# First loads of a hybrid encoder layer put in one written list on SyncE, with the norm weight folded into the split of K's weights

## The chip, the cores and the metric

The kernel runs on 8 cores of one Trainium2 chip. Each core has its own engines: TensorE (PE, with its weight load PEld), VectorE (DVE), ScalarE (ACT), GpSimd (POOL) and SyncE (SP), and 16 DMA engines which all queues of the core share. The cores exchange nothing; each computes 256 of the 2048 tokens. The metric is the device time in microseconds of the slowest core.

## The reference, cut to what matters

One layer of a hybrid encoder on x (2048 x 1024, float32):

```
h = rms_norm(x, norm1_w);  z = h @ w_in
o_A = gated linear attention, 4 heads (K 64, V 128), forget gate from a rank-16 projection
      (log_sigmoid(low @ w2 + b) / 16), then rms_norm per head and silu(r)
o_B = sliding-window attention, 8 query heads, 2 key heads, partial rotary, learned sinks
x = x + concat(o_A, o_B) @ w_out
x = x + (silu(conv(gate)) * conv(up)) @ w_down      # conv of width 3 over rms_norm(x) @ w_up, 2 x 2816 columns
out = rms_norm(x, final_norm_w)
```

The linear attention has a state that runs over all tokens, so a core needs a summary of the tokens before its own.

## The kernel before

Every product is made from float32r parts: an operand is split into a high part (ScalarE, a copy) and a low part (VectorE, raw minus high), and one block of 128 contraction rows costs three matmuls (helper `three`, lines 529 to 531). The weights of the own tokens and of the feed-forward part come as a stream of chunks of 512 KB (`CHUNKS`: sk, sv, sq0 to sq3, k0 and so on). SyncE issues their loads in order (L442) and waits for a slot; in the first part there are four slots, so chunk 4 waits until PE is done with chunk 0. Items `w_n` in the lists of ACT and DVE are the splits of chunk n (L902, L1197).

The first 225 us mix two jobs. The *prefix* job goes over 14 tiles of 128 earlier tokens: `cols_i` and `rows_i` split a tile in its two layouts (L912/L1213, and with the mean square L919/L922/L1217), `Ka_i`, `Kb_i` project K and the low-rank gate in two halves of the 1024 rows, `lowT`, `pre`, `ghi`, `glo`, `cum` turn that into the decay, and `KXa` to `KXd` add K^T X to four PSUM banks. The *own* job handles 384 tokens (own and window): `square0/1` (L976) and the PE item `rstd` (L593) give their mean square, `h0/h1` and `h_lo0/1` (L985, L1306) scale them by norm1 and split them, `sk`, `sv`, `sq0` and the rest project them, `rope` makes the angles, `levels`, `times`, `span` the attention inside the own block. Then `sums` (L1077, L1537), `S0`, `S1` make the state, and `intra0/1` the own contribution. After that come the output projection and 22 steps of the feed-forward part, and at the end the final norm: tile 1 of the output is stored in two pieces, then tile 0.

The order of the items on PE, ACT and DVE and of GpSimd's first loads is written out by hand in `ORDER`. An engine runs its list strictly in order; an item whose wait is not met holds up all behind it. K's weights (`wkl`, 1088 KB in four DMAs) are loaded by SyncE first, multiplied by norm1 in place on DVE (`wkln0` to `wkln3`, L1500), then split by ACT (L1100) and DVE (L1506). All else that the start needs is loaded by GpSimd in the order params, cols0, consts, own0, pos, rows0, own1, w2, window, masks, cols1, w_low, rows1 (own0 and own1 are the two halves of the own tokens, 768 KB each). SyncE begins the chunk stream only when rows0 has landed (`sp.wait_ge(sem("xr_load0"), 16)`).

The first load that waits for more than a slot is chunk 22 (out0): its place in memory is that of the own job, so SyncE waits for `all_freed("act")` and `all_freed("dve")`, that is, until every own step has been taken out of PSUM.

Of the kernel before, what the change touches and what calls it, by code (L numbers as in the profile page):

```python
# [120 lines left out]
ORDER = {  # L121
    "loads": """
        params cols0 consts own0 pos rows0 own1 w2 window masks cols1 w_low rows1
    """.split(),
    "pe": """
        Ka_0 Kb_0 rstd sk sv lowT_0 sq0 pre_0 sq1 rope_sk Ka_1 rope_sq0 low cum_0 Kb_1 sq2 lowT_1 KXa_0 KXc_0 pre_1
        rope_sq1 KXb_0 rope_sq2 KXd_0 sq3 Ka_2 cum_1 k0 KXc_1 Kb_2 KXb_1 KXa_1 KXd_1 lowT_2 score1_0 pre_2 Ka_3
        Kb_3 rope_sq3 cum_2 k1 lowT_3 KXa_2 pre_3 KXc_2 KXb_2 KXd_2 svT2 Ka_4 cum_3 svT0 Kb_4 score1_1 KXa_3 KXc_3
        KXb_3 lowT_4 KXd_3 pre_4 score0 q0 q1 Ka_5 cum_4 Kb_5 v0 lowT_5 KXa_4 pre_5 KXc_4 KXb_4 KXd_4 gk Ka_6 Kb_6
        cum_5 v2 v1 KXb_5 KXa_5 lowT_6 KXc_5 pre_6 KXd_5 r0 Ka_7 v3 Kb_7 cum_6 r1 KXa_6 lowT_7 KXc_6 pre_7 KXb_6  # L130
        KXd_6 Ka_8 rcol turn0 Kb_8 r2 cum_7 lowT_8 r3 pre_8 KXc_7 KXb_7 svT1 KXa_7 KXd_7 vA Ka_9 turn10 cum_8 Kb_9
        vB pv0 KXa_8 KXc_8 lowT_9 KXb_8 pre_9 KXd_8 turn11 Ka_10 Kb_10 cum_9 span0 KXb_9 KXc_9 KXa_9 KXd_9 lowT_10
        score2_0 pre_10 Ka_11 pv1 cum_10 Kb_11 span1 KXc_10 lowT_11 KXb_10 KXa_10 KXd_10 pre_11 score2_1 Ka_12
        Kb_12 cum_11 span2 span3 lowT_12 KXb_11 KXc_11 span4 pre_12 KXa_11 KXd_11 turn21 Ka_13 span5 Kb_13 span6
        cum_12 lowT_13 turn20 pre_13 KXa_12 vC pv2 KXb_12 cum_13 span7 KXc_12 KXb_13 KXd_12 span8 KXc_13 KXa_13
        KXd_13 intra0 S0 S1 intra1
    """.split(),
    "act": """
        wkl0 wkl1 cols_0 wkl2 wkl3 h0 square0 square1 w2 w_0 h1 w_1 rows_0 w_2 rstd Kb_0 sk w_3 sine lowT_0 cols_1
        gate_w pre_0 sq0 sq1 rows_1 w_4 ghi_0 cum_0 w_5 w_6 Kb_1 cols_2 sq2 lowT_1 pre_1 ghi_1 w_7 cum_1 rows_2  # L140
        cols_3 Kb_2 w_8 sq3 lowT_2 pre_2 ghi_2 rows_3 cum_2 Kb_3 lowT_3 cols_4 pre_3 ghi_3 svT2 cum_3 lowb svT0 w_9
        rows_4 Kb_4 lowT_4 cols_5 w_10 pre_4 rows_5 ghi_4 Kb_5 cum_4 w_11 cols_6 lowT_5 v0 pre_5 w_12 exp0 ghi_5 gk
        w_13 exp1 cum_5 v2 rows_6 Kb_6 w_14 v1 lowT_6 cols_7 w_15 pre_6 ghi_6 w_16 diff rows_7 v3 Kb_7 cols_8 cum_6
        w_17 lowT_7 pre_7 rcol ghi_7 rows_8 turn0 Kb_8 lowT_8 cum_7 cols_9 pre_8 ghi_8 vA svT1 levels0 turn10 cum_8
        rows_9 pv0 Kb_9 cols_10 lowT_9 vB pre_9 ghi_9 turn11 cum_9 levels1 rows_10 Kb_10 cols_11 w_18 lowT_10
        levels2 pre_10 ghi_10 rows_11 pv1 cum_10 Kb_11 cols_12 lowT_11 pre_11 ghi_11 rows_12 cum_11 Kb_12 exp2
        lowT_12 cols_13 levels3 pre_12 turn21 ghi_12 w_19 rows_13 Kb_13 cum_12 lowT_13 turn20 pre_13 w_20 ghi_13
        w_21 pv2 vC cum_13 silu sums w_22 w_23 S0 w_24 S1
    """.split(),
    "dve": """  # L150
        wkln0 wkl0 wkln1 wkln2 wkl1 wkln3 wkl2 wkl3 cols_0 h_lo0 rope w_0 h_lo1 w_1 rstd tables w_2 Kb_0 newton sv
        w_3 sine gate_w cols_1 rope_sk pre_0 w_4 glo_0 low rope_sq0 cum_0 Kb_1 rows_0 cols_2 w_5 rope_sq1 rope_sq2
        pre_1 w_6 glo_1 w_7 rows_1 cum_1 rows_2 Kb_2 k0 cols_3 score1_0 pre_2 glo_2 rope_sq3 Kb_3 cum_2 rows_3
        cols_4 pre_3 glo_3 k1 cum_3 w_8 q_first w_9 Kb_4 score1_1 rows_4 score0 cols_5 pre_4 glo_4 lowb q0 w_10
        rows_5 Kb_5 q1 cum_4 cols_6 w_11 pre_5 w_12 glo_5 gk norm0 cum_5 w_13 Kb_6 w_14 cols_7 pre_6 rows_6 w_15
        glo_6 w_16 r0 norm1 cum_6 Kb_7 cols_8 rows_7 r1 pre_7 w_17 glo_7 Kb_8 rows_8 cum_7 cols_9 r3 r2 pre_8
        levels0 glo_8 mult cum_8 levels1 Kb_9 times0 cols_10 pre_9 levels2 glo_9 rows_9 cum_9 span0 times1 Kb_10
        cols_11 score2_0 pre_10 rows_10 glo_10 w_18 times2 cum_10 Kb_11 cols_12 rows_11 span1 levels3 pre_11 glo_11
        score2_1 span2 Kb_12 cum_11 span3 norm2 span4 cols_13 times3 pre_12 glo_12 span5 rows_12 span6 Kb_13 cum_12
        rows_13 pre_13 w_19 glo_13 w_20 w_21 cum_13 span7 span8 sums w_22 w_23 w_24  # L160
# [4 lines left out]
def program(nc, t_in, out):  # L165
# [254 lines left out]

    with nc.Block() as block:
        @block.sync
        def _(sp):
            for q in range(KD // 2):
                sp.dma_start(wkl_raw[:, 2 * q:2 * q + 2], t_in["wkl"].rearrange("p (k n) -> p k n", k=KD)
                             [:, 2 * q:2 * q + 2]).then_inc(sem(f"wkl_load{q}"), 16)
# [1358 lines left out]
```

## Time and profile before

| | us |
|---|---|
| median of 3 runs | 477.12 (465.1 to 500.4) |
| the profiled execution | 464.73 |
| its span, slowest core (core 3) | 462.9 |
| spans of the eight cores | 456.4 to 462.9 |
| PE busy on core 3 | 427.1 |
| DVE, ACT, POOL busy on core 3 | 350.1, 281.1, 55.3 |

The span goes from the first to the last instruction of the core. The profiled execution's time is 1.8 us longer than the span; 0.4 us under the lowest of the three runs and 12.4 us under their median.

### The profile page before, as it was taken

Reading aid. Unit: us, or ns where it says so; the run is one execution under the profiler, and the core shown is the slowest. Engines: PE = TensorE matmul, PEld = TensorE weight load, DVE = VectorE, ACT = ScalarE, POOL = GpSimd, SP = SyncE. Lnnn points to the kernel's source line nnn. Section 1 sums busy time; section 2 is a strip of 40 time slices with the busy share of each in tenths; the row PEclk is TensorE's granted clock in tenths of the full one; section 3 lists DMA queues with packets and bytes.
Section 4 is the critical chain, followed back from the end, with each engine's and each line's share of the span. In section 5 each row is a group of like instructions: output and inputs, shape, how many; then the busy total and the mean of one; then the engine's idle time right before and its main releaser. Section 6 shows DMA issues by size and latency. Waiting matters only on the chain.

```text
span 462.9 us, 8201 instructions; the slowest of 8 cores (456.4 to 462.9 us)
## 1 busy us (share of the span) xinstructions
PE 427.1 (92%) x3146; PEld 396.1 (86%) x3146; DVE 350.1 (76%) x635; ACT 281.1 (61%) x500; POOL 55.3 (12%) x95
## 2 busy tenths in 40 slices
PE   0669999999999999898999999999999999999993
PEld 0559999889999896796988999999999999999992
DVE  3758795778685899878666878888788788788764
...
GB/s 217 252 268 168 62 181 137 137 182 118 118 177 181 138 92 92 93 45 2 183 270 104 308 121 185 183 188 183 185 183 184 183 182 184 183 182 193 36 0 91
DMA packets 19846, 71.44 MB, mean 154 GB/s; under 512 B 2259, under 2 KB 2403, under 8 KB 19808
## 3 DMA queue, kind: packets, MB, share of 16 engines
...
q0 software_dynamic: 4976, 18.42, 12.4%
...
q10 hardware_dynamic: 144, 0.20, 0.1%
...
## 4 chain that ended last, share of the span: by engine, by line
PE 74%; DVE 7%; DMA 7%; ACT 6%; issue 3%; POOL 2%; DVEq 0%; ACTq 0%; POOLq 0%
PE own_ps L529 8%; PE own_ps L530 8%; PE own_ps L531 8%; PE kx_ps L529 7%; PE kx_ps L531 7%; PE kx_ps L530 7%; DMA x_rows_raw<-in_x_rows 5%; PE r_ps L529 4%; PE a_ps L529 4%; PE r_ps L531 4%; PE r_ps L530 4%; PE a_ps L531 4%; PE a_ps L530 4%; DMA w_raw<-in_stream 2%; PE own_ps L676 1%
## 5 line engine op out<-in xcount | busy, mean ns | idle before, releaser
L1197 DVE TENSOR_TENSOR w_split<-w_raw,w_split 128x1024 fp32r<-128x1024 f32 x96 | 116.8, 1218 | 9.4 <-ACT w_split L902 9.3
L902 ACT ACTIVATE w_split<-w_raw 128x1024 fp32r<-128x1024 f32 x96 | 100.3, 1047 | 6.2 <-DMA w_raw<-in_stream 6.1
L529 PE MATMUL own_ps<-h_hi,w_split 128*128 128x258 f32 (+1 forms) x320 | 92.9, 290 | 4.7 <-DVE w_split L1197 4.2
L530 PE MATMUL own_ps<-h_lo,w_split 128*128 128x258 f32 (+1 forms) x320 | 92.3, 288 | 0.0
L531 PE MATMUL own_ps<-h_hi,w_split 128*128 128x258 f32 (+1 forms) x320 | 92.2, 288 | 0.0
L529 PEld LDWEIGHTS own_ps<-h_hi,w_split 128*128 128x128 f32 x320 | 61.3, 192 | 6.3 <-DVE w_split L1197 4.8
L530 PEld LDWEIGHTS own_ps<-h_lo,w_split 128*128 128x128 f32 x320 | 61.3, 191 | 0.4
L531 PEld LDWEIGHTS own_ps<-h_hi,w_split 128*128 128x128 f32 x320 | 61.1, 191 | 0.0
L529 PE MATMUL kx_ps<-kd_hi,x_rows_hi 128*128 128x256 f32 x112 | 34.1, 305 | 2.4 <-DVE kd_lo L1257 2.1
L1142 ACT ACTIVATE conv_gate<-gate_scaled,params 128x256 f32<-128x256 f32 x22 | 13.2, 602 | 37.4 <-DVE gate_scaled L1590 37.4
L529 PE MATMUL kx_ps<-w_split,gated_hi 128*128 128x512 f32 x88 | 34.7, 395 | 0.5 <-DVE gated_lo L1623 0.5
L530 PE MATMUL kx_ps<-w_split,gated_hi 128*128 128x512 f32 x88 | 34.8, 395 | 0.0
L531 PE MATMUL kx_ps<-w_split,gated_lo 128*128 128x512 f32 x88 | 34.8, 395 | 0.0
L531 PE MATMUL kx_ps<-kd_hi,x_rows_lo 128*128 128x256 f32 x112 | 32.1, 286 | 0.0
L530 PE MATMUL kx_ps<-kd_lo,x_rows_hi 128*128 128x256 f32 x112 | 32.0, 286 | 0.0
L529 PE MATMUL a_ps<-wkl_hi,x_cols_hi 128*128 128x272 f32 x56 | 17.5, 313 | 15.4 <-DVE x_cols_lo L1213 15.4
L1146 ACT ACTIVATE conv_up<-up_scaled,params 128x256 f32<-128x256 f32 x22 | 13.3, 602 | 28.8 <-DVE up_scaled L1590 28.7
L529 PEld LDWEIGHTS kx_ps<-kd_hi,x_rows_hi 128*128 128x128 f32 x112 | 21.7, 194 | 4.8 <-DVE kd_lo L1257 2.9
L529 PE MATMUL a_ps<-h_hi,w_split 128*128 128x258 f32 x88 | 25.3, 288 | 0.0
L530 PE MATMUL a_ps<-h_lo,w_split 128*128 128x258 f32 x88 | 24.9, 284 | 0.0
L531 PE MATMUL r_ps<-h_hi,w_split 128*128 128x258 f32 x88 | 24.9, 283 | 0.0
L531 PE MATMUL a_ps<-h_hi,w_split 128*128 128x258 f32 x88 | 24.9, 283 | 0.0
...
## 6 DMA issues: line engine op xcount, KB each, us to landing
w_raw<-in_stream SPq DMA_DIRECT2D x96, 512.0 KB, 4.4
x_cols_raw<-in_x_cols POOLq DMA_DIRECT2D x14, 512.0 KB, 4.7
x_rows_raw<-in_x_rows POOLq DMA_DIRECT2D x14, 512.0 KB, 4.1
x_own<-in_x_own POOLq DMA_DIRECT2D x2, 768.0 KB, 13.9
...
masks_in<-in_masks POOLq DMA_DIRECT2D x1, 512.0 KB, 18.0
final_norm<-in_final_norm_w POOLq DMA_DIRECT2D x1, 512.0 KB, 4.7
out_dram<-fin SPq DMA_DIRECT2D x1, 512.0 KB, 3.6
```

Of the source, the lines that this page charges most:

```text
L529: pe.matmul(dst, lhs[0], rhs[0], start=first, stop=False, skip_group_check=check)
L530: pe.matmul(dst, lhs[0], rhs[1], start=False, stop=False, skip_group_check=check)
L531: return pe.matmul(dst, lhs[1], rhs[0], start=False, stop=last, skip_group_check=check)
L676: last = pe.matmul(second(o, w), kq[r, l, c], second(kq[r, l, c], w), start=True, stop=True)
L902: act.activation(w_parts[slot(n)][0], w_raws[slot(n)][:], ACT.Copy).then_inc(sem("w_hi"), 1)
L1142: act.activation(cg[u][:], zg[u][:, 2:MIX], ACT.Identity, scale=cw[:, 2, c:c + 1], bias=cb[:, c:c + 1]).then_inc(sem("gate_tap"), 1)
L1146: act.activation(cu[u][:], zu[u][:, 2:MIX], ACT.Identity, scale=cw[:, 2, NF + c:NF + c + 1], bias=cb[:, NF + c:NF + c + 1]).then_inc(sem(" ...
L1197: dve.tensor_tensor(lo, w_raws[slot(n)][:], hi.bitcast(F32), ALU.subtract).then_inc(sem("w_lo"), 1)
```

## The change

1. SyncE gets a list of its own: wkl0 own0 w_0 own1 w_1 w_2 wkl1 wlow w_3 wkl2 window wkl3 w_4 w_5 w_6 masks w_7, then the rest of the chunks. The wait for rows0 ahead of the stream is gone. GpSimd loads the rest: params consts w2 pos cols0b cols0a cols1 rows1 rows0. Tile 0 of x_cols comes, and is split, in two halves.
2. The in-place product of K's weights with norm1 (four DVE instructions of 128x544) is dropped. ScalarE's split takes norm1 as its scale, VectorE's low part is (raw x norm1) - high. As the scale differs by block, each does eight instructions of 128x272 in place of four of 128x544.
3. PE starts with rstd sk sv sq0 rope_sk and only then does Ka_0 Kb_0; before it was Ka_0 Kb_0 rstd sk sv. The rest of the four lists is rearranged as well: among others `mult` now stands behind `cum_8` on DVE, `silu` is moved ahead of `cum_10` on ACT, `pv2` is PE's last step before S0 and stands behind `sums` on ACT, and intra0 follows S1.
4. At the end tile 0 is finished and stored first, then tile 1 in two halves of 512 columns (before: tile 1 as 384 and 640 columns, then tile 0).

```diff
     "loads": """
-        params cols0 consts own0 pos rows0 own1 w2 window masks cols1 w_low rows1
+        params consts w2 pos cols0b cols0a cols1 rows1 rows0
+    "sp": """
+        wkl0 own0 w_0 own1 w_1 w_2 wkl1 wlow w_3 wkl2 window wkl3 w_4 w_5 w_6 masks w_7
     "pe": """
-        Ka_0 Kb_0 rstd sk sv lowT_0 sq0 pre_0 sq1 rope_sk Ka_1 rope_sq0 low cum_0 Kb_1 sq2 lowT_1 KXa_0 KXc_0 pre_1
+        rstd sk sv sq0 rope_sk Ka_0 Kb_0 svT2 rope_sq0 Ka_1 lowT_0 sq1 pre_0 Kb_1 rope_sq1 sq2 lowT_1 cum_0 low
-        KXd_13 intra0 S0 S1 intra1
+        KXd_13 pv2 S0 S1 intra0 intra1
     "act": """
-        wkl0 wkl1 cols_0 wkl2 wkl3 h0 square0 square1 w2 w_0 h1 w_1 rows_0 w_2 rstd Kb_0 sk w_3 sine lowT_0 cols_1
+        h0 w2 wkl0 square0 w_0 square1 h1 cols_0 w_1 cols_1 w_2 sine rstd sk rows_0 wkl1 wkl2 sq0 wkl3 w_3 w_4 Kb_0
-        w_21 pv2 vC cum_13 silu sums w_22 w_23 S0 w_24 S1
+        lowT_13 pre_13 ghi_13 cum_13 sums pv2 w_22 w_23 S0 S1 w_24
     "dve": """
-        wkln0 wkl0 wkln1 wkln2 wkl1 wkln3 wkl2 wkl3 cols_0 h_lo0 rope w_0 h_lo1 w_1 rstd tables w_2 Kb_0 newton sv
+        tables h_lo0 w_0 rope h_lo1 rstd w_1 cols_0 w_2 cols_1 newton sv wkl0 wkl1 sine wkl2 wkl3 rope_sk w_3 Kb_0
...
         def _(sp):
-            for q in range(KD // 2):
-                sp.dma_start(wkl_raw[:, 2 * q:2 * q + 2], ...).then_inc(sem(f"wkl_load{q}"), 16)
-            sp.wait_ge(sem("xr_load0"), 16)
-            for n in range(len(CHUNKS)):
+            for item in ORDER["sp"]:
+                name, n = stage(item)
+                if name == "w":
+                    stream(n)
+                else:
+                    first_load(sp, item)
...
                 if item.startswith("wkl"):            # ScalarE
                     q = int(item[3])
-                    act.wait_ge(sem("wkl_n"), q + 1)
-                    ks = slice(2 * q, 2 * q + 2)
-                    act.activation(wkl_hi[:, ks], wkl_raw[:, ks], ACT.Copy).then_inc(sem("wkl_hi"), 1)
+                    act.wait_ge(sem(f"wkl_load{q}"), 16)
+                    act.wait_ge(sem("param_load"), 16)
+                    for k in (2 * q, 2 * q + 1):
+                        act.activation(wkl_hi[:, k], wkl_raw[:, k], ACT.Copy, scale=norm1[:, k:k + 1]
+                                       ).then_inc(sem("wkl_hi"), 1)
...
                     for k in (2 * q, 2 * q + 1):      # VectorE
+                        dve.wait_ge(sem("wkl_hi"), k + 1)
+                        dve.scalar_tensor_tensor(out=wkl_lo[:, k], in0=wkl_raw[:, k], scalar=norm1[:, k:k + 1],
+                                                 in1=wkl_hi[:, k].bitcast(F32), op0=ALU.mult, op1=ALU.subtract
+                                                 ).then_inc(sem("wkl_lo"), 1)
```

## Rows read from the trace of the kernel before

**Rows 1.** Spans and granted TensorE clock of the cores.

```profile
core 1: 456.4 us, clock 0.998
...
core 3: 462.9 us, clock 0.981
```

**Rows 2.** PE's waits, core 3: total us, times, longest us.

```profile
PE a_ps L529 <- DVE x_cols_lo L1213: 15.4, 1, 15.4
...
PE kx_ps L529 <- DVE kd_lo L1257: 2.1, 3, 0.9
```

**Rows 3.** PE in order of time, core 3: start us, length us.

```profile
15.41 0.60 PE L529 MATMUL a_ps<-wkl_hi,x_cols_hi 128*128 128x272 f32 x1 [15.41 <-DVE x_cols_lo L1213]
...
18.30 0.39 PE L529 MATMUL a_ps<-wkl_hi,x_cols_hi 128*128 128x272 f32 x1
...
19.91 5.74 PE L593 MATMUL own_ps<-x_own_square,consts 128*128 128x384 f32 x16
29.80 0.69 PE L529 MATMUL own_ps<-h_hi,w_split 128*128 128x384 f32 x1 [4.16 <-DVE w_split L1197]
...
36.72 0.33 PE L529 MATMUL own_ps<-h_hi,w_split 128*128 128x384 f32 x1
...
40.88 0.27 PE L559 MATMUL a_ps<-consts,low_aug 128*128 128x128 f32 x1
```

**Rows 4.** PE's waits, core 1.

```profile
PE a_ps L529 <- DVE x_cols_lo L1213: 16.7, 1, 16.7
...
PE own_ps L529 <- DVE w_split L1197: 1.7, 1, 1.7
```

**Rows 5.** ACT in order of time, core 3; in brackets what ended its idle time.

```profile
14.26 2.13 ACT L985 ACTIVATE h_hi<-x_own,params 128x384 fp32r<-128x384 f32 x4 [0.89 <-DMA x_own<-in_x_own]
...
21.27 1.49 ACT L976 ACTIVATE x_own_square<-x_own 128x1536 f32<-128x1536 f32 x1 [3.49 <-DMA x_own<-in_x_own]
...
27.44 1.06 ACT L902 ACTIVATE w_split<-w_raw 128x1024 fp32r<-128x1024 f32 x1 [4.38 <-DMA w_raw<-in_stream]
```

**Rows 6.** The two DMA queues from 4 to 9 us (q0 GpSimd's, q1 SyncE's): packets, MB.

```profile
q0 software_dynamic: 184, 0.62, 49.9%
q1 hardware_dynamic: 278, 0.54, 39.2%
```

**Rows 7.** Line 425, the loads of wkl: issues, then time to landing.

```profile
L425 SPq DMA_DIRECT2D wkl_raw<-in_wkl x4: 376/418/433, 0.7 to 2.1; - x4
...
DMA to landing us min/median/max: 2.9/5.5/8.9
```

**Rows 8.** Stage 12 to 16 us, core 1 (last columns: clock, DMA share, GB/s).

```profile
12.00:16.00 4.00, 0.00 (x0) 0.00 (x0) 2.53 (x4) 1.79 (x3) 0.00 (x0) 1.00 1.00 334
```

**Rows 9.** DVE in order of time, core 3: the angles of rope.

```profile
18.55 0.35 DVE L1290 CAST rotated<-positions 128x384 f32<-128x384 int32 x1
...
23.75 0.36 DVE L1301 TENSOR_SCALAR cos<-cos 128x384 f32<-128x384 f32 x1
```

**Rows 10.** The same stage on core 3.

```profile
12.00:16.00 4.00, 0.59 (x2) 0.59 (x3) 2.50 (x3) 3.11 (x7) 0.00 (x0) 1.00 0.96 167
```

**Rows 11.** Groups by form: count, busy us, mean ns, idle before.

```profile
L1306 DVE SCALAR_TENSOR_TENSOR h_lo<-x_own,params,h_hi 128x384 fp32r<-128x384 f32 x8 | 4.4, 613 | 1.9 <-ACT h_hi L985 1.9
L985 ACT ACTIVATE h_hi<-x_own,params 128x384 fp32r<-128x384 f32 x8 | 4.3, 601 | 0.9 <-DMA x_own<-in_x_own 0.9
...
L1100 ACT ACTIVATE wkl_hi<-wkl_raw 128x544 fp32r<-128x544 f32 x4 | 2.5, 648 | 7.2 <-DVE wkl_raw L1500 7.2
```

**Rows 12.** Stage 190 to 200 us, core 3.

```profile
190.00:200.00 10.00, 8.20 (x73) 7.38 (x72) 8.48 (x20) 8.65 (x26) 1.31 (x3) 0.80 0.10 39
```

**Rows 13.** ACT in order of time, around the state, core 3.

```profile
229.10 1.06 ACT L902 ACTIVATE w_split<-w_raw 128x1024 fp32r<-128x1024 f32 x1 [0.67 <-DMA w_raw<-in_stream]
```

**Rows 14.** DMA issues by line, last 13 us: KB, us to landing.

```profile
out_dram<-fin SPq DMA_DIRECT2D x1, 512.0 KB, 3.6
out_dram<-fin SPq DMA_DIRECT2D x1, 320.0 KB, 2.6
```

More of the change, by code:

```diff
@@ L140 @@
[L140 to L144, printed above, removed]
@@ L152 @@
[L152 to L156, printed above, removed]
@@ L157 @@
[L157 to L160, printed above, removed]
+        tables h_lo0 w_0 rope h_lo1 rstd w_1 cols_0 w_2 cols_1 newton sv wkl0 wkl1 sine wkl2 wkl3 rope_sk w_3 Kb_0
@@ new lines @@
+        rows_0 w_4 rope_sq0 pre_0 rope_sq1 glo_0 Kb_1 gate_w cum_0 cols_2 w_5 rope_sq2 low pre_1 w_6 glo_1 rows_1
+        cum_1 rope_sq3 Kb_2 score1_0 w_7 cols_3 q_first rows_2 w_8 pre_2 glo_2 w_9 Kb_3 k0 cum_2 w_10 k1 pre_3 w_11
+        glo_3 q1 cols_4 rows_3 q0 cum_3 lowb rows_4 Kb_4 cols_5 score0 pre_4 glo_4 cum_4 w_12 rows_5 Kb_5 cols_6
+        w_13 score1_1 pre_5 norm0 gk glo_5 cum_5 Kb_6 w_14 cols_7 rows_6 pre_6 w_15 glo_6 w_16 cum_6 rows_7 Kb_7 r0
+        r1 w_17 norm1 pre_7 cols_8 glo_7 w_18 cum_7 rows_8 Kb_8 r2 cols_9 r3 levels0 pre_8 levels1 glo_8 cum_8 mult
@@ L423, in _, with stream @@
         def _(sp):
[L424 to L429 removed]
+            def stream(n):
                 s = slot(n)
@@ L442, in _ @@
                 sp.dma_start(w_raws[s][:], t_in["stream"][n]).then_inc(sem(f"w_load{s}"), 16)
-            sp.wait_ge(sem("fin1"), 1)
-            sp.dma_start(out[P:2 * P, 384:], fin[1][:, 384:]).then_inc(sem("store"), 16)
+            for item in ORDER["sp"]:
[4 more added lines that the diff above has]
+                    first_load(sp, item)
+            for n in range(sum(stage(item)[0] == "w" for item in ORDER["sp"]), len(CHUNKS)):
+                stream(n)
             sp.wait_ge(sem("fin0"), 2)
             sp.dma_start(out[0:P, :], fin[0][:]).then_inc(sem("store"), 16)
+            sp.wait_ge(sem("fin1"), 1)
+            sp.dma_start(out[P:2 * P, 512:], fin[1][:, 512:]).then_inc(sem("store"), 16)
             sp.wait_ge(sem("store"), 48)
@@ L910, in prefix @@
                 elif name == "cols":
-                    act.wait_ge(sem(f"xc_load{u}"), 16 * (i // 2 + 1))
-                    act.activation(xc[u][1][:], xc[u][0][:], ACT.Copy).then_inc(sem("xc_hi"), 1)
+                    if i == 0:
+                        for half in range(2):
+                            ks = slice(half * KD // 2, (half + 1) * KD // 2)
+                            act.wait_ge(sem(("xc_load0", "x0_load")[half]), 16)
+                            act.activation(xc[0][1][:, ks], xc[0][0][:, ks], ACT.Copy).then_inc(sem("xc_hi"), 1)
+                    else:
+                        act.wait_ge(sem(f"xc_load{u}"), 16 * (i // 2 + 1))
+                        act.activation(xc[u][1][:], xc[u][0][:], ACT.Copy).then_inc(sem("xc_hi"), 1)
                 elif name == "rows":
@@ L1173, in _ @@
             act.wait_ge(sem("fin_rstd"), 2)
-            act.activation(fin[1][:, 0:384], fin[1][:, 0:384], ACT.Copy, scale=frs[:, 1:2]
+            act.activation(fin[1][:, 0:512], fin[1][:, 0:512], ACT.Copy, scale=frs[:, 1:2]
                            ).then_inc(sem("fin_first"), 1)
             act.wait_ge(sem("fin_first"), 1)
-            act.dma_start(out[P:2 * P, 0:384], fin[1][:, 0:384]).then_inc(sem("store"), 16)
+            act.dma_start(out[P:2 * P, 0:512], fin[1][:, 0:512]).then_inc(sem("store"), 16)
         @block.vector
@@ L1211, in prefix @@
                 elif name == "cols":
-                    dve.wait_ge(sem("xc_hi"), i + 1)
-                    dve.tensor_tensor(xc[u][2][:], xc[u][0][:], xc[u][1][:].bitcast(F32), ALU.subtract
-                                      ).then_inc(sem("xc_lo"), 1)
+                    if i == 0:
+                        for half in range(2):
+                            ks = slice(half * KD // 2, (half + 1) * KD // 2)
+                            dve.wait_ge(sem("xc_hi"), half + 1)
+                            dve.tensor_tensor(xc[0][2][:, ks], xc[0][0][:, ks], xc[0][1][:, ks].bitcast(F32), ALU.subtract
+                                              ).then_inc(sem("xc_lo"), 1)
+                    else:
+                        dve.wait_ge(sem("xc_hi"), i + 2)
+                        dve.tensor_tensor(xc[u][2][:], xc[u][0][:], xc[u][1][:].bitcast(F32), ALU.subtract
+                                          ).then_inc(sem("xc_lo"), 1)
                 elif name == "rows":
@@ L1651, in _ @@
             add_eps(1)
+            dve.wait_ge(sem("fin_rstd"), 1)
+            dve.wait_ge(sem("y_norm"), 2)
+            dve.tensor_scalar(fin[0][:, 512:], fin[0][:, 512:], frs[:, 0:1], None, ALU.mult).then_inc(sem("fin0"), 1)
             y_norm(3)
```

123 lines of the change are left out of this document (68 added, 55 removed).

## The prediction

> **What bounds the kernel now.** I read the busy times first: PE works 427.1 us (the table above) of core 3's 462.9 [rows 1], so 35.8 us of PE idle, and time at less than full clock, are all that a new order can win. The list of PE's waits says where they lie: 15.4 us before the first matmul [rows 2], 4.2 us before the first product with a stream chunk [rows 3], and then only crumbs, the largest group 2.1 us in three (the last row of that group). The start is thus the one large piece. There PE's own timeline shows two more losses. The first 12 matmuls need 2.89 us (15.41 to 18.30), 0.24 us each, about twice the later pace: some 1.4 us lost to a cold clock. After the idle 4.16 us the product sk, 24 matmuls, takes 6.92 us (29.80 to 36.72), while the equal product sv takes 4.16 us (36.72 to 40.88): 2.8 us lost at the lower of the two clock levels [rows 3]. So core 3 loses 15.4 + 1.4 + 4.2 + 2.8 = 23.8 us at the start. Core 1 waits 16.7 + 1.7, has no such second slow stretch, and ends 6.5 us earlier [rows 1, 4]. What releases PE in the start are transfers, as ACT's timeline shows: it stands idle until own0 is there at 14.26, own1 at 21.27 and chunk 0 at 27.44 [rows 5].
>
> **Change 1, the start.** The loads are the same bytes in another order, so I lay them out by queue. From 4 to 9 us both queues were active and moved 0.54 and 0.62 MB [rows 6]: equal shares. SyncE's fourth wkl load, which ends 1.06 MB of its queue, was issued at 2.1 and landed 8.9 us later, at 11.0 [rows 7]. In the new list own0 ends 1.02 MB of that queue: I put it at 10.7, in place of 14.3. From there each queue gets half of 334 GB/s (core 1 with full transfers [rows 8]), 0.16 MB per us: w_0 13.9, own1 18.6, w_1 21.7. GpSimd's queue holds 2.6 MB and is through by about 22, after which SyncE has it all: w_2 24, w_3 27, wkl3 30.
>
> ACT then: h0 10.7 to 12.8 (2.13 us [rows 5]), w2 and wkl0 to 14.1, square0 (1.49) to 15.6, w_0 (1.06) to 16.6, square1 18.6 to 20.1, h1 to 22.2, cols_0, w_1, cols_1, w_2 to 26.4. DVE: h_lo0 to 16.0, w_0 to 17.8, then rope, which takes 5.6 us (18.55 to 24.11 [rows 9]) and stands ahead of h_lo1: to 23.4, h_lo1 (four of 0.55) to 25.6, msq, w_1 to 27.3. PE: the first half of rstd starts at 15.6 and is cold, 19.7; its second half 20.1 to 22.7; half of sk to 24.8, wait for h_lo1 until 25.6, sk done 27.7; sv, whose chunk is split at 27.3, to 31.9; sq0, rope_sk to 35.4; Ka_0; Kb_0 waits some 0.4 for the last low part of K's weights (38.1 on DVE, which has had no free moment since 16.6); lowT_0 waits some 0.5 for DVE, which first does rope_sk and w_3. Lost at the start: 15.6 + 1.5 cold + 0.4 + 0.8 + 0.4 + 0.5 = 19.2 us, against 23.8: a gain of **4.6 us** on core 3. PE starts no earlier; what goes is the wait for chunk 0 and the slow clock behind it.
>
> That rate is core 1's. Core 3 moved only 167 GB/s from 12 to 16 us, with its DMA engines 96% busy [rows 10], which costs its queues 2 us of full transfer; I don't know what it depends on. If it returns, own1 and all behind come 2 us later and the gain is 2.6. On a core like core 1 the losses were 16.7 + 1.7 [rows 4] + 1.4 = 19.8, so it gains only 0.6. The slowest core counts: between 2.6 and 4.6 I take 3.6.
>
> The Trainium skill, "DMA: Bandwidth & Descriptors", section on issuing engines not being separate DMA queues, speaks against expecting much here: transfers of different engines run on the same 16 engines and interleave, and issuing from several only saves issue time. By that rule nothing is won in bytes, only by their order, and here the trace agrees: the two queues have equal shares [rows 6].
>
> **Change 2, the norm weight.** DVE drops four products and four subtractions of 128x544 (some 0.67 us apart, 5.4 us) and does eight fused ones of 128x272. No such row exists; the same form with 384 elements takes 613 ns, 0.55 us apart in a series [rows 11], and at 272 I take 0.43, 3.4 us in all: DVE saves about 2 us (1 us if 272 costs like 384). ACT did four in 2.5 us and does eight, by the row with a scale at 384 (0.53 apart) some 0.44 each: 3.5 us, 1 us more [rows 11]. ACT's surplus lies before w_3, where PE is busy with sv; DVE's saving is in the schedule above. No separate term. If ACT's cover is gone it costs 1 us.
>
> The Trainium skill, "VectorE: DVE Perf Modes", section on the TRN2 errata, says that an instruction of VectorE or ScalarE with a source in SBUF carries a fixed extra latency, which speaks against cutting four into eight. Its table has 224 cycles at 1.2 GHz per ScalarE instruction, so by an estimate from it four more cost 0.75 us; the 1 us above is about the same.
>
> **Change 3, the middle.** The prefix chain and the levels are reshuffled. The one wait with an edit that bears on it: in DVE's list `mult`, 4 us of work, stood ahead of cum_8, and PE then waited 0.9 us for kd_lo, the longest of that group [rows 2]; now cum_8 goes first. I book **0.9 us**, and 3 us either way as the bound for the rest: the middle holds about 8 us of idle, in crumbs, and 2 us of clock from 190 to 200 us, where the mean granted clock is 0.80 [rows 12].
> At the state, pv2's 2.1 us on PE take the place of intra0's 2.1 us as the cover for the first split of the sums: nothing. But ACT now frees pv2 behind the eight splits of sums, 3.8 us after the last KX, and SyncE holds chunk 22 until then; before, it could go 0.7 us before that point. Chunks 22 and 23 came about 3.5 and 5.3 us after issue (ACT still waited 0.7 us for 23 [rows 13]); so ACT has 22 at 7.4 and 23 at 9.2, is done with both splits and S0, S1 at 11.4 after the last KX, and PE needs the state at 2.1 + 6.1 + 4.2 = 12.4. Hidden, with 1 us to spare; see the third rival.
>
> **Change 4, the end.** The last store was 512 KB, issued at 458.85, 3.6 us to landing; now 256 KB are last, for which the 320 KB row gives at most 2.6 [rows 14]. It is issued at about 459.0, since DVE does the scaling of tile 0 (0.5 us) ahead of tile 1: 462.45 becomes 461.6, **0.8 us** gained; between 0 and 1.
>
> **Sum.** 3.6 + 0.9 + 0.8 = 5.3 us. The profiled execution took 464.73, so 459.4 us. That execution is 12.4 us below the median of the three runs and 0.4 below the lowest; my number is for executions like it, a gain of 1.1%.
>
> **Rivals.**
> First, more is won. If core 3's slow stretch of transfers doesn't return, the start gives 4.6; and if PE no longer idles enough at 190 to 205 us for its clock to fall (2.0 us [rows 12], 1.4 in the 5 us behind), and the crumbs shrink by the 3 us of my bound: 464.7 - 4.6 - 0.9 - 0.8 - 3.4 - up to 3 gives 452 to 455. For it: core 1 has clock 0.998 and 456.4 [rows 1]. Against: nothing in the edit is aimed there that I can trace.
> Second, the transfers hide it. If GpSimd's queue takes more than its half, own0 is there no sooner than 14.3 and the whole start is 3.6 us later; only the end and mult are left: 463.0. For it: after 18.6 us chunk 0 needed 8.8 us beside that queue [rows 5]. Against: the equal shares [rows 6], and that SyncE's list is issued first.
> Third, on the other side, the ring at the state. If chunk 22 lands 8.8 us after its issue, as chunk 0 did, ACT stands at its split until 12.7 after the last KX, gets 23 at 16.1, and the state at 18.2 rather than 12.4: PE idles 5.8 us, after which, as at 29.80, the clock costs 2.8 more [rows 3], and ACT's next split and mix_hi add about 1.5. That is 10.1 - 5.3 = 4.8 us slower: 469.5. It decides from a landing of about 4.5 us on. Against it: no other queue is active there.
>
> **Chances.** The forecast's case 0.50 (457 to 462), more won 0.20, transfers hide it 0.20, the ring 0.07, the rest 0.03. A measurement of this kernel tells about 2% from no change, 9.3 us here: faster means under 455.4, which is the first rival; slower means over 474, which needs the ring and a worse middle together. The range takes in the first rival's upper part, the second, and the nearer part of the third: 452.5 to 468.
>
> **What the profile would show.** PE's first instruction is the L593 group at 15 to 16 us, in two parts; the wait of L529 for w_split is under 1.5 us and the granted clock from 25 to 40 us is full; ACT's h_hi starts by 11 and the second square by 19 to 21; the kd_lo wait at 160 us is gone; L1500 is gone and L1506 has eight instructions under 0.5 us; PE doesn't wait for the state. The forecast is wrong if own0 lands after 13, if DVE's full list (rope ahead of h_lo1) makes PE wait over 2 us inside sk, or if new waits of over 3 us in all stand between 60 and 225 us.

## The result and the profile after

The changed kernel takes 461.29 us (median of six runs, 459.42 to 475.5), the kernel before, run beside it, 465.71 us (463.48 to 500.4); the ratio is 0.9911 with an interval of 0.9882 to 0.994, a gain of 4 us where 5.3 were forecast, inside the range and under 2%. The profiled execution of the changed kernel takes 461.03 us, 3.7 us less than that of before. Both kernels have executions in which all cores of one die are slowed; they are left out of every mean below.

The spans of two cores and the clock, after, answer to [rows 1]:

```profile
core: us from the first to the last instruction, mean granted TensorE clock
...
core 1: 452.4 us, clock 0.995
...
core 3: 459.2 us, clock 0.983
```

PE's waits on core 3 after (us in total, times, longest) answer to [rows 2]:

```profile
PE own_ps L614 <- ACT x_own_square L1003: 15.1, 1, 15.1
PE kx_ps L806 <- ACT o_square L1147: 2.2, 1, 2.2
PE r_ps L580 <- DVE low_aug L1257: 1.9, 3, 0.9
PE kx_ps L547 <- DVE kd_lo L1293: 1.4, 2, 1.1
...
PE own_ps L547 <- DVE h_lo L1342: 0.2, 1, 0.2
```

The wait for the first split chunk (4.2 us in [rows 3]) is gone, but the second row is new. It stands behind the state, at 231.5 us.

The start of the changed kernel on ACT, core 3 (start, length, instruction, in brackets the idle time before and what ended it), against [rows 5]:

```profile
9.54 2.13 ACT L1012 ACTIVATE h_hi<-x_own,params 128x384 fp32r<-128x384 f32 x4 [7.52 <-DMA params<-in_params]
12.38 0.42 ACT L1132 ACTIVATE w_aug<-w_raw 128x256 fp32r<-128x256 f32 x1 [0.71 <-DMA w_raw<-in_w]
...
13.53 1.47 ACT L1003 ACTIVATE x_own_square<-x_own 128x1536 f32<-128x1536 f32 x1
14.90 1.04 ACT L923 ACTIVATE w_split<-w_raw 128x1024 fp32r<-128x1024 f32 x1
15.85 1.47 ACT L1003 ACTIVATE x_own_square<-x_own 128x1536 f32<-128x1536 f32 x1
```

The same stretch on PE:

```profile
15.14 7.94 PE L614 MATMUL own_ps<-x_own_square,consts 128*128 128x384 f32 x16 [15.14 <-ACT x_own_square L1003]
...
25.37 0.44 PE L547 MATMUL own_ps<-h_hi,w_split 128*128 128x384 f32 x1 [0.21 <-DVE h_lo L1342]
...
34.94 0.58 PE L547 MATMUL a_ps<-wkl_hi,x_cols_hi 128*128 128x272 f32 x1
```

And the mean clock of two stretches (length, PE busy and instructions, granted clock, DMA share, GB/s):

```profile
20.00:25.00 5.00, 5.00 (x21) 1.00 0.98 330
25.00:30.00 5.00, 4.79 (x28) 1.00 0.76 254
```

against this one of before:

```profile
30.00:35.00 5.00, 5.00 (x16) 0.50 0.32 131
```

On core 3 PE begins 0.3 us sooner than before and then stops only for 0.2 (on cores 0, 1 and 7 for 1.0 to 1.3, also for h_lo). Before, its clock stood at the lower level (0.50) from 30 to 35 us; now it is at the upper one throughout. ACT no longer waits for the second half of the own tokens or for chunk 0. It waits for the small tile params, which is GpSimd's first load, at 1.3 us, but which lands only 8.2 us later (the row of line 426 below), and then 0.7 us for w2, another small load of GpSimd's. The second half of the own tokens was issued at 2.1 and landed 12.5 us later, at 14.6, so it is there when the second square comes up at 15.85.

For all eight cores I split the span at two marks: the first product with the state (L780 before, L801 after), and the first square of the output (L1167, L1196). In each stretch idle is its length less PE's busy time, and clock is (1 - granted clock) times its length. The table has the mean of the eight cores, us, from one execution of each kernel; the last column is experiment e2_state_old.

| | before | after | after, old state order |
|---|---|---|---|
| idle 0 to 60 | 19.4 | 15.9 | 16.1 |
| clock 0 to 60 | 1.1 | 0.0 | 0.0 |
| idle 60 to 160 | 2.6 | 1.8 | 1.8 |
| idle and clock, 160 to the state | 7.3 | 6.3 | 7.1 |
| from the state to the first square | 219.4 | 220.6 | 219.4 |
| from the first square to the end | 8.96 | 8.24 | 8.28 |

So the mean core wins 4.6 us at the start, 0.8 in the middle, about 1 ahead of the state and 0.7 at the end, and gives back 1.2 behind the state. (That is 5.9 us, against 5.3 between the mean spans. Part of the difference is that PE's first matmuls are slower now, which is no idle time; see below.) Core 3, the slowest, gives back 3.5 there (219.3 becomes 222.8), of the 6.4 us it had won until then.

That is seen on ACT, core 3, around the state (against [rows 13]):

```profile
218.73 0.65 ACT L1096 ACTIVATE swa_out<-own_ps 128x512 f32<-128x512 f32 x1
224.54 1.06 ACT L923 ACTIVATE w_split<-w_raw 128x1024 fp32r<-128x1024 f32 x1 [5.15 <-DMA w_raw<-in_stream]
225.83 1.06 ACT L923 ACTIVATE w_split<-w_raw 128x1024 fp32r<-128x1024 f32 x1 [0.23 <-DMA w_raw<-in_stream]
...
231.61 0.67 ACT L1147 ACTIVATE o_square<-kx_ps 128x258 f32<-128x258 f32 x2
```

The first row is pv2, the step that frees chunk 22's place. ACT then has nothing it may do for 5.15 us. All behind it is late, and PE ends up waiting for o_square, 2.2 us. From 230 to 235 us its granted clock is then 0.69, which by the rule of the clock rows in the table above is another 1.5 us; on cores 0 and 7, where PE stood 1.8 us, it stays at 1.00.

Why the chunk took so long is told by that stretch by the us, core 3 (here with ACT's busy time):

```profile
220.00:221.00 1.00, 0.00 (x0) 1.00 0.71 33
221.00:222.00 1.00, 0.00 (x0) 1.00 0.13 16
222.00:223.00 1.00, 0.00 (x0) 1.00 0.89 303
223.00:224.00 1.00, 0.00 (x0) 1.00 1.18 397
```

and by core 1, where pv2 ended at 215.95:

```profile
216.00:217.00 1.00, 0.00 (x0) 1.00 0.18 33
217.00:218.00 1.00, 0.00 (x0) 1.00 0.88 266
218.00:219.00 1.00, 0.00 (x0) 1.00 1.06 389
```

Once the bytes flow they flow alike. But they begin to flow about 1 us after the slot is free on core 1, and on core 3, but for 12 packets (0.05 MB) at 220.7, about 2.6 us after it. It isn't SyncE that is late: it issues the load at 215.96 on core 1 and at 219.41 on core 3, within 0.1 us of the end of pv2. ACT stood 3.25 us on core 1, which loses nothing behind the state, and 5.1 to 5.4 us on cores 0, 3 and 7, which lose 1.8 to 3.5.

Chunk 22 is only half of it. On core 2 it came as early as on core 1, but chunk 23 did not, and that core loses 1.0:

```profile
217.55 1.06 ACT L923 ACTIVATE w_split<-w_raw 128x1024 fp32r<-128x1024 f32 x1 [3.30 <-DMA w_raw<-in_stream]
220.56 1.06 ACT L923 ACTIVATE w_split<-w_raw 128x1024 fp32r<-128x1024 f32 x1 [1.95 <-DMA w_raw<-in_stream]
```

If ACT's three waits for chunks 22, 23 and 24 are added, the cores fall into groups: 4.1 and 4.5 us cost 0 and 0.1 (cores 1 and 4), 5.0, 5.2 and 5.3 cost 0.6, 0.8 and 1.0 (cores 5, 6 and 2), 6.4 to 6.9 cost 1.8 to 3.5 (cores 0, 3 and 7).

The rows on the split of K's weights by form, 0 to 60 us (against [rows 11]; count, busy us, mean ns):

```profile
L1128 ACT ACTIVATE wkl_hi<-wkl_raw,params 128x272 fp32r<-128x272 f32 x8 | 3.6, 509 | 0.0
L1536 DVE SCALAR_TENSOR_TENSOR wkl_lo<-wkl_raw,params,wkl_hi 128x272 fp32r<-128x272 f32 x8 | 3.5, 496 | 0.1
```

And the stores at the end (against [rows 14]; KB, us to landing):

```profile
out_dram<-fin SPq DMA_DIRECT2D x1, 512.0 KB, 2.7
...
out_dram<-fin SPq DMA_DIRECT2D x1, 256.0 KB, 3.0
```

### The profile page after: what moved, and what is told of

It reads as the page before. It is cut to its first block, busy times and chain, and to the rows that moved or that the text cites. A ratio compares the mean times of both kernels' runs of the same rounds, so it can differ in the third digit from the quotient of the medians.

```text
span 459.2 us, 8214 instructions; the slowest of 8 cores (450.7 to 459.2 us)
## 1 busy us (share of the span) xinstructions
PE 428.6 (93%) x3146; PEld 396.2 (86%) x3146; DVE 347.1 (76%) x636; ACT 281.9 (61%) x505; POOL 54.0 (12%) x91
## 4 chain that ended last, share of the span: by engine, by line
PE 70%; DVE 11%; DMA 7%; ACT 7%; issue 4%; POOL 1%; SPq 0%; DVEq 0%; ACTq 0%; POOLq 0%
PE kx_ps L547 7%; PE kx_ps L549 7%; PE kx_ps L548 7%; PE own_ps L547 7%; PE own_ps L549 7%; PE own_ps L548 7%; PE a_ps L547 4%; PE a_ps L548 4%; PE a_ps L549 4%; PE r_ps L549 3%; PE r_ps L547 3%; PE r_ps L548 3%; DMA x_rows_raw<-in_x_rows 3%; DMA consts<-in_consts 2%; DMA w_raw<-in_stream 2%
## 5 line engine op out<-in xcount | busy, mean ns | idle before, releaser
L548 PE MATMUL own_ps<-h_lo,w_split 128*128 128x258 f32 (+1 forms) x320 | 91.2, 285 | 0.0
L547 PEld LDWEIGHTS own_ps<-h_hi,w_split 128*128 128x128 f32 x320 | 60.4, 189 | 1.4 <-DVE h_lo L1342 0.5
L549 PEld LDWEIGHTS own_ps<-h_hi,w_split 128*128 128x128 f32 x320 | 60.2, 188 | 0.0
L549 PE MATMUL r_ps<-h_hi,w_split 128*128 128x258 f32 x88 | 24.9, 283 | 0.0
L547 PE MATMUL r_ps<-h_hi,w_split 128*128 128x258 f32 x88 | 24.9, 283 | 0.0
L548 PE MATMUL r_ps<-h_lo,w_split 128*128 128x258 f32 x88 | 24.9, 282 | 0.0
## 6 DMA issues: line engine op xcount, KB each, us to landing
x_cols_raw<-in_x_cols POOLq DMA_DIRECT2D x2, 256.0 KB, 12.5
```

The costliest lines, as they stand in the source:

```text
L547: pe.matmul(dst, lhs[0], rhs[0], start=first, stop=False, skip_group_check=check)
L548: pe.matmul(dst, lhs[0], rhs[1], start=False, stop=False, skip_group_check=check)
L549: return pe.matmul(dst, lhs[1], rhs[0], start=False, stop=last, skip_group_check=check)
```

## The experiments

Each time is given as the slowest core's span, then the mean core's span, as means over 4 to 12 executions of that kernel (reference points: before 463.6 and 460.2, after 459.1 and 455.0), and as the ratio to before with its interval. From one execution to the next the mean core scatters by 0.3 to 0.8 us (standard deviation), the slowest core by 0.2 to 1.9.

**e1_tail_old.** The changed kernel with the end of before.

```diff
-            sp.wait_ge(sem("fin0"), 2)
-            sp.dma_start(out[0:P, :], fin[0][:]).then_inc(sem("store"), 16)
             sp.wait_ge(sem("fin1"), 1)
-            sp.dma_start(out[P:2 * P, 512:], fin[1][:, 512:]).then_inc(sem("store"), 16)
+            sp.dma_start(out[P:2 * P, 384:], fin[1][:, 384:]).then_inc(sem("store"), 16)
+            sp.wait_ge(sem("fin0"), 2)
+            sp.dma_start(out[0:P, :], fin[0][:]).then_inc(sem("store"), 16)
```

> The changed kernel with the end of the kernel before: tile 1 finished first and stored as 384 and 640 columns, tile 0 stored last as 512 KB. Theory: the new end is worth what the trace shows between the first square of the final norm and the end of the span, 9.0 us before and 8.2 after, so this is 0.8 us slower than the changed kernel, and that stage reads 9.0 on every core. Rival: the end depends on the total of 1 MB and not on the order; then 0.0 to 0.3 us.

Measured: 459.1 and 455.4, ratio 0.9902 (0.9871 to 0.9933). The last stage is 8.96 us on every core, against 8.24. In the total this is below the scatter; in the stage it is plain.

**e9_before_new_tail.** The other way round: the kernel before with that diff reversed, so with only the new end.

> The kernel before with only the new end (tile 0 finished and stored first, tile 1 in two halves of 512 columns). Theory: the time from the first square of the output to the end goes from 8.96 to 8.24 us on every core, 0.7 us off the time, nothing else moves. Rival: the end gives nothing in the total because the last store then waits for the first; then the stage stays at 8.9.

Measured: the stage is 8.23 us; 462.0 and 458.9, ratio 0.9986 (0.9956 to 1.0015), where the runs of before beside it have 463.3 and 460.0. So the end is worth 0.7 us from both sides. The last store has half the bytes but needs 3.0 us in place of 3.6.

**e2_state_old.** The changed kernel with the order around the state as before: pv2 in its old place, and with it intra0 on PE and the split of chunk 24 on ACT.

```diff
 pe:
-KXa_12 KXb_12 span7 ... KXd_13 pv2 S0 S1 intra0 intra1
+KXa_12 KXb_12 pv2 span7 ... KXd_13 intra0 S0 S1 intra1
 act:
-ghi_13 cum_13 sums pv2 w_22 w_23 S0 S1 w_24
+ghi_13 pv2 cum_13 sums w_22 w_23 S0 w_24 S1
```

> The changed kernel with the order around the state as before: on PE pv2 stands ahead of span7, and intra0 ahead of S0; on ACT pv2 stands ahead of cum_13, and the split of chunk 24 between S0 and S1. Theory: in the changed kernel pv2 is freed on ACT behind the eight splits of sums, chunk 22 is issued some 4 us later against the last KX, ACT stands in front of it 5.2 us on core 3, and the squares that PE waits for come late: 2.2 us of idle on core 3 and 1.8 us of clock, on the mean of the cores 1.0 us more idle than before in the 20 us behind the first L801. So PE's wait at L806 for o_square is gone on all cores, and the kernel is 1 to 3 us faster than the changed one. Rival: the stage is bound by something else (the squares themselves, DVE's low part of mix); then the wait moves to another line and the time stays within 0.5 us.

Measured: 456.1 and 454.0, ratio 0.9838 (0.9818 to 0.9859). On ACT, core 3, both chunks are there when the eight splits of the sums are done:

```profile
215.91 3.02 ACT L1104 ACTIVATE kxT_hi<-kx_ps,params 128x256 fp32r<-128x256 f32 x8 [4.49 <-PE kx_ps L549]
218.77 2.06 ACT L923 ACTIVATE w_split<-w_raw 128x1024 fp32r<-128x1024 f32 x2
221.11 0.57 ACT L1116 ACTIVATE state<-a_ps 64x128 f32<-64x128 f32 x2 [0.28 <-PE a_ps L549]
```

PE's wait at L806 is gone, and from the state to the first square all eight cores need 219.4 us again. On core 3 SyncE now issues chunk 22 at 214.3, as soon as DVE is done with span8 (its last own step, until 214.2), 5.1 us sooner than in the changed kernel. The transfers themselves are no quicker: on core 7 chunk 22 is there 5.5 us after its issue, and nothing is lost.

**e12_state_old_2.** The same diff once more, beside e8, e9 and e11.

> The changed kernel with only the state's steps in the order of before, once more, to have it beside the last one on the same chip and to see whether its gain repeats. If the ring at the state is what the changed kernel gives back, it is again 2 to 3.5 us below the changed kernel, at a ratio of 0.982 to 0.986 to the kernel before; if that was chance, it is near 0.991.

Measured: 456.4 and 454.1, ratio 0.9855 (0.9811 to 0.9899): it repeats. So the new order around the state costs the mean core 1 us and the slowest core 2.7 to 3.0, since the chunks come late on some cores and not on others, and the time is that of the slowest. The traces name pv2, which holds the load back; no run moves it alone, and the split of chunk 24 ahead of mix_hi and the squares may have a part (ACT waits up to 1.1 us for it, on core 3). (In the table above the mean spans of the two kernels are both 454.2: that execution of the changed kernel was 0.8 us better than its own mean.) This version is the fastest of all, 1.5% below before.

**e3_norm_on_dve.** The changed kernel with norm1 multiplied in place on DVE as before.

```diff
-tables h_lo0 w_0 rope h_lo1 rstd w_1 cols_0 w_2 cols_1 newton
+wkln0 tables h_lo0 w_0 rope h_lo1 rstd w_1 cols_0 w_2 wkln1 wkln2 cols_1 wkln3 newton
```

> The changed kernel with the norm weight multiplied into K's weights by VectorE in place again, four instructions of 128x544, and both splits in four instructions of 128x544; the products stand at the head of DVE's list (the first) and behind w_2 and cols_1 (the others). All else as changed. Theory: VectorE is the bound from 12 to 44 us (busy without a gap in the trace of the changed kernel), so some 1.9 us more of its work (5.4 against 3.5) show in full at the start, as waits of PE for DVE ahead of Kb_0 and lowT_0: 1.5 to 2.5 us slower. Rival: it is hidden, and what counts at the start is the order of the loads: within 0.5 us.

Measured: 460.8 and 456.5, ratio 0.9939 (0.9919 to 0.9958): 1.5 us more than the changed kernel, 1.1 of it idle in the first 60 us. On core 0, where these two waits are 1.0 us and none in the changed kernel:

```profile
25.04 0.44 PE L547 MATMUL own_ps<-h_hi,w_split 128*128 128x384 f32 x1 [1.69 <-DVE h_lo L1340]
...
38.04 0.36 PE L547 MATMUL a_ps<-wkl_hi,x_cols_hi 128*128 128x272 f32 x1 [0.89 <-DVE wkl_lo L1540]
```

DVE's timeline in the changed kernel (core 3) has no gap of over 0.3 us from 11.8 to 44 us, so more work for it there comes out as waits of PE.

**e4_mult_first.** The changed kernel with `mult` ahead of cum_8 again.

```diff
-glo_8 cum_8 mult
+glo_8 mult cum_8
```

> The changed kernel with `mult` (4 us of VectorE) ahead of cum_8 again. Theory, the prediction's term: PE waits for kd_lo of tile 8 about 0.9 us again, so 0.9 us slower, and the idle of 60 to 160 us rises from 1.8 to 2.6 us on the mean of the cores. Rival: other work now covers it, and the 0.8 us less idle of this stage come from elsewhere in the reordering: within 0.3 us.

Measured: 461.5 and 457.7, ratio 0.9962 (0.9944 to 0.998). Idle from 60 to 160 us is 2.8 us against 1.8, and PE's own wait is back (core 7):

```profile
156.24 0.39 PE L547 MATMUL kx_ps<-kd_hi,x_rows_hi 128*128 128x256 f32 x1 [1.73 <-DVE kd_lo L1293]
```

The stage moves by 1.0 us, where 0.8 was expected, the total by 2.5. For the other 1.5 us I have no cause; nothing else was edited.

**e5_k_weights_first.** The changed kernel with all of K's weights ahead of the own tokens in SyncE's list.

```diff
-wkl0 own0 w_0 own1 w_1 w_2 wkl1 wlow w_3 wkl2 window wkl3 w_4
+wkl0 wkl1 wkl2 wkl3 own0 w_0 own1 w_1 w_2 wlow w_3 window w_4
```

> The changed kernel with all four loads of K's weights ahead of own0 in SyncE's list (wkl0 to wkl3, own0, w_0, own1 and so on). Theory: the gain of the start lies in the order of the bytes. SyncE's queue moves some 0.22 MB per us there by the changed kernel's trace, 0.8 MB more ahead of the own tokens makes own0 3.5 us later; since h0 waited for params until 9.5 on core 3, PE starts 2.3 us later, at 17.4, and about 2 us of it reach the end: 2 us slower than the changed kernel. Rival: VectorE's full list is the only bound of the start, and it has slack in front: under 0.7 us.

Measured: 464.6 and 459.8, ratio 1.0016 (0.9985 to 1.0047). On ACT, core 4:

```profile
18.28 2.13 ACT L1012 ACTIVATE h_hi<-x_own,params 128x384 fp32r<-128x384 f32 x4 [16.27 <-DMA x_own<-in_x_own]
```

The 816 KB put ahead move own0 on core 4 from 7.2 us in the changed kernel to 18.3, on core 3 from 8.3 to 14.7, where I expected 3.5 us, and the mean core loses 4.8 us of the 5.2 gained, where I expected 2.

**e6_own_on_gpsimd.** The own tokens issued by GpSimd as before, the rest as changed.

```diff
 loads:
-params consts w2 pos cols0b
+params consts own0 w2 pos own1 cols0b
```

> The changed kernel with the two loads of own tokens on GpSimd's list (params consts own0 w2 pos own1 cols0b and so on), SyncE's list without them. Theory: it counts in which queue they stand, for in the changed kernel's trace GpSimd's queue moves nothing before 6 us and 0.12 MB per us after; own0 ends 1.1 MB of it, so it lands at about 16 in place of 8.3, PE starts at 20 to 21, and the kernel is 4 to 6 us slower than the changed one. Rival: the engine of the queue doesn't matter, only the byte order: 0 to 2 us.

Measured: 463.2 and 459.5, ratio 0.9993 (0.9972 to 1.0014). On ACT, core 4:

```profile
17.18 2.13 ACT L1012 ACTIVATE h_hi<-x_own,params 128x384 fp32r<-128x384 f32 x4 [15.16 <-DMA x_own<-in_x_own]
```

Behind params and consts (361 KB) in GpSimd's queue own0 comes 10 us later on core 4 (7 on core 3) than behind wkl0 (272 KB) in SyncE's. The chunks move forward in SyncE's list at the same time, so this is not the queue alone.

**e7_stream_late.** The changed kernel with all chunks behind the other loads in SyncE's list.

```diff
-wkl0 own0 w_0 own1 w_1 w_2 wkl1 wlow w_3 wkl2 window wkl3 w_4
+wkl0 own0 own1 wkl1 wlow wkl2 window wkl3 w_0 w_1 w_2 w_3 w_4
```

> The changed kernel with the chunks behind K's weights in SyncE's list: wkl0 own0 own1 wkl1 wlow wkl2 window wkl3 w_0 w_1 w_2 w_3. PE, ACT and DVE lists as changed. Theory: chunk 0 ends 3.6 MB of the queue and lands at about 22; ACT stands in front of its split, ahead of square1, so the second half of rstd comes at 25 and sk ends at 34 to 35 in place of 29.7, with the lower clock in between: 5 to 8 us slower. Rival: the own tokens alone make the gain: under 2 us.

Measured: 472.2 and 467.0, ratio 1.0184 (1.0138 to 1.0229). ACT, core 7:

```profile
29.16 1.06 ACT L923 ACTIVATE w_split<-w_raw 128x1024 fp32r<-128x1024 f32 x1 [14.37 <-DMA w_raw<-in_stream]
30.12 1.47 ACT L1003 ACTIVATE x_own_square<-x_own 128x1536 f32<-128x1536 f32 x1
```

The loss is 12 us and not 5 to 8, because ACT's list has w_0 ahead of the second square: one late chunk holds up two steps. PE stands 11.3 us, then works at the lower clock level (5.7 us of clock in the first 60).

**e8_before_no_wait.** The kernel before without SyncE's wait for rows0.

```diff
-            sp.wait_ge(sem("xr_load0"), 16)
```

> The kernel before, with only SyncE's wait for rows0 ahead of the chunk stream taken out. My theory is that the start wins by the order of all first loads (own tokens ahead of K's weights and of the tiles), and that the wait for rows0 by itself was worth little: without it four chunks of 512 KB share the transfers with own0 and own1, so chunk 0 is there near 14 us instead of 27 but own1 comes at 25 to 28 instead of 21. Expected: PE's first wait unchanged or up to 2 us longer, the wait for the first split chunk gone or changed into one for the own tokens, the time within 2 us of the kernel before. Rival: the wait was the whole fault of the old start; then this kernel alone wins the 4 us.

Measured: 466.2 and 462.8, ratio 1.0061 (1.003 to 1.0092): 2.8 us slower, a bit outside the 2 us I gave. ACT, core 7:

```profile
18.07 2.14 ACT L984 ACTIVATE h_hi<-x_own,params 128x384 fp32r<-128x384 f32 x4 [3.92 <-DMA x_own<-in_x_own]
...
28.17 1.48 ACT L975 ACTIVATE x_own_square<-x_own 128x1536 f32<-128x1536 f32 x1 [6.58 <-DMA x_own<-in_x_own]
```

The rival, that the wait was the fault, falls. Taken out alone it lets the chunks crowd out the own tokens, which have to come first.

**e10_params_first.** e2 with params as SyncE's first load, wkl0 behind w_2, square0 directly behind h0 on ACT, and rope first on DVE.

```diff
 sp:
-wkl0 own0 w_0 own1 w_1 w_2 wkl1 wlow
+params own0 w_0 own1 w_1 w_2 wkl0 wkl1 wlow
 act:
-h0 w2 wkl0 square0 w_0 square1 h1
+h0 square0 w2 w_0 square1 h1
 dve:
-tables h_lo0 w_0 rope h_lo1 rstd w_1 cols_0
+rope h_lo0 w_0 h_lo1 rstd w_1 tables cols_0
```

> The version with the state's order of before (e2_state_old) and another start: SyncE's list begins params own0 w_0 own1 w_1 w_2 wkl0 wkl1; GpSimd's begins consts pos w2; ACT does square0 right behind h0 and wkl0 behind rows_0; DVE does rope first, in the time in which it stood idle, and tables behind w_1. Theory: PE starts at 12 to 12.5 rather than at 15.1, but VectorE was busy without a gap from 11.8 to 44 us and starts only some 1.3 us earlier, so most of the 3 us comes back as waits of PE for DVE before 60 us: 0.5 to 1.5 us faster than e2_state_old. Rival: the start is bound by the transfers, and 3 us are won.

Measured: 458.5 and 455.3, ratio 0.9885 (0.9827 to 0.9943). That is 1.3 us slower than e2 on the mean core and 2.4 on the slowest, where 0.5 to 1.5 us faster was expected. PE, core 3, and below it the clock:

```profile
10.40 4.84 PE L614 MATMUL own_ps<-x_own_square,consts 128*128 128x384 f32 x8 [10.40 <-ACT x_own_square L1003]
19.67 5.34 PE L614 MATMUL own_ps<-x_own_square,consts 128*128 128x384 f32 x8 [4.43 <-ACT x_own_square L1003]
```

```profile
20.00:25.00 5.00, 5.00 (x9) 0.53 1.00 340
```

PE begins 4.7 us sooner than in the changed kernel, does eight matmuls, and waits 4.4 us for the second half. Behind the gap it works at the lower level. The early start is given back, in idle and in clock.

**e11_square_first.** e2 with ACT's first steps in another order, no load moved.

```diff
-h0 w2 wkl0 square0 w_0 square1 h1 cols_0
+h0 square0 w2 square1 w_0 h1 wkl0 cols_0
```

> The changed kernel with the state's steps in the order of before (pv2 taken out ahead of cum_13 and sums) and ScalarE's first steps as h0 square0 w2 square1 w_0 h1 wkl0 in place of h0 w2 wkl0 square0 w_0 square1 h1. No load is moved. Theory: what holds PE's first matmul at 15.1 us is ScalarE's order and not a transfer, so PE begins at about 13.3; if the own tokens' second half has landed by 14 to 15 us the first 16 matmuls run without a gap, chunk 0's split comes 0.3 us later than now, and about 1 us is won over the kernel that has only the state changed. Rival: the second half is not there, ScalarE stands for it ahead of chunk 0's split, and nothing or less than nothing is won.

Measured: 461.0 and 457.6, ratio 0.9951 (0.9935 to 0.9967), so 3.5 to 4.6 us worse than e12 beside it; the rival holds. PE, core 1:

```profile
13.44 4.82 PE L614 MATMUL own_ps<-x_own_square,consts 128*128 128x384 f32 x8 [13.44 <-ACT x_own_square L1003]
20.42 4.54 PE L614 MATMUL own_ps<-x_own_square,consts 128*128 128x384 f32 x8 [2.16 <-ACT x_own_square L1003]
...
30.21 0.44 PE L547 MATMUL own_ps<-h_hi,w_split 128*128 128x384 f32 x1 [3.16 <-DVE h_lo L1342]
```

On this core own1 lands at 18.9. In e2's order ACT would split chunk 0 meanwhile; here it stands, and chunk 0, h1 and h_lo1 are all late.

## Why the prediction came out as it did

The time was within 2 us of the forecast, but two of its steps missed in opposite directions and partly cancel.

**The state, wrong.** The step said that chunks 22 and 23 come 3.5 and 5.3 us after issue and that the wait is "Hidden, with 1 us to spare". The mechanism in it (pv2 is freed behind the eight splits, SyncE holds the chunk) fits. What failed are the landing times: I took one core's for all. Counted from SyncE's issue of chunk 22, ACT can split it after 3.2 to 5.3 us and chunk 23 after 4.8 to 7.3, by core. The point from which it costs, a landing of 4.5 us for chunk 22, fits cores 0, 3 and 7 (5.1 to 5.3, cost 1.8 to 3.5) and cores 1 and 4 (3.2, cost 0 and 0.1), but cores 2, 5 and 6 lose 1.0, 0.6 and 0.8 at 3.3, 4.0 and 3.2: there chunk 23 needed 6.0 to 6.3, where the step had 5.3. e2 and e12 price the order around the state at 1 us on the mean core and 2.7 to 3.0 in the time. So the third rival, given 0.07, was half there: at its own place, at a landing between my two. In all seven kernels that have the old order here, every core needs 219.3 to 219.7 us from the state to the first square; in the changed kernel single cores need up to 222.8.

**The start, mis-sized.** The parts that I laid out came well: PE first at 15.14 (forecast 15.6), sk done near 27.6 (27.7), Ka_0 at 34.94 (35.4), no lower clock level. But the term was 3.6 us (4.6 for core 3, 0.6 for a core like core 1), and core 3 gained 7.8, core 1 2.8 and the mean core 4.6. Both single cores won 2 to 3 us more than the step gave them; that the mean core came near 3.6 is in part luck. (One part isn't in these sums: the first 16 matmuls take 7.9 us now, the same 16 took 5.74 in the warm place [rows 3], so the cold start costs 2.2, not 1.5; in the old order it cost 1.4.) Three reasons. Core 3's slow stretch at 12 to 16 us [rows 10] didn't return (it moved 331 GB/s there, not 167), and I had averaged over its return. The second half of the own tokens landed at 14.6, not 18.6. And of the small waits that I booked (0.4 + 0.8 + 0.4 + 0.5) core 3 has only 0.2 us at h_lo before sk ends, and little later: it is idle 15.7 us in the first 60, 15.1 of it ahead of the first matmul. On cores 0, 1 and 7 the wait at h_lo is 1.0 to 1.3, longer than booked.

**The queues' shares, wrong but harmless.** I put both queues at equal shares from [rows 6], and own0 at 10.7. From 4 to 9 us the changed kernel has:

```profile
q1 hardware_dynamic: 211, 0.98, 69.0%
q0 software_dynamic: 80, 0.23, 18.7%
```

In this stretch SyncE's queue gets four times GpSimd's bytes, and own0 lands near 8.3. Most of that is GpSimd's queue starting late: it moved 1 packet until 6 us, then 16, 28 and 35 in the three following us. From 9 to 14 us the turns are equal in packets, though not in bytes:

```profile
q1 hardware_dynamic: 228, 1.08, 59.2%
q0 software_dynamic: 230, 0.70, 40.7%
```

What I took for the binding load was not: h0 waits for params in the slow queue until 9.5. The late landing of one and the early one of the other gave nearly the time I wrote for PE's start, which is luck. Of the section of the Trainium skill that I cited, "Issuing engines are not separate DMA queues" in "DMA: Bandwidth & Descriptors", the part that all transfers run on the same engines holds. That initiating from several only saves issue time is not borne out by e6, where the same two loads cost 4.5 us more when GpSimd issues them, though e6 moves the chunks forward too. The same page of the Trainium skill, section "Queues, rings and completion order", says that each DMA engine takes turns between queues packet by packet. The 228 against 230 packets from 9 to 14 us agree with it; why GpSimd's queue had so few before is open.

**Order, and not the wait.** That what is won at the start is won by the order of the bytes is shown by e5 (own tokens behind K's weights: nearly all is lost), e7 (chunks last: 12 us lost) and e8 (the wait alone out: 2.8 us lost). No single load is enough: own0, chunk 0 and own1 have to come in turn. These runs show that the order of the loads is needed, not that it is enough: PE's new order, own job first, is in all of the changed versions, and no run has the new loads with the old order of PE.

**The norm weight, half right.** ACT's four instructions in 1.75 us and DVE's four in 1.73 are the 0.44 and 0.43 each that I took. "No separate term" was true only since my schedule had it inside: e3 shows it to be worth 1.5 us, as DVE is full there. The cut of four into eight, against which I had set the Trainium skill's "VectorE: DVE Perf Modes", section on the TRN2 errata, shows in ACT's mean of one, 509 ns at 272 elements against 648 at 544 [rows 11]. No run has the cut alone, so what it is worth in PE's time is not shown.

**mult, right in its stage.** 0.9 forecast, 0.8 in the table and 1.0 in e4. The wait at 160 us is gone as forecast on core 3; the group as a whole only went from 2.1 to 1.4 us, since another of 1.1 came up.

**The end, right.** 0.8 forecast, 0.72 in the stage in both directions.

**The middle.** I allowed 3 us either way; about 1 us came, in crumbs ahead of the state, and no experiment traces it. Its clock loss was not removed, on core 3 it even grew (3.7 to 5.5 us between 160 us and the state). The upper part of the first rival needed that loss to go.
